# A hybrid attention and convolution layer on eight cores: running sums and masks on pairs of key blocks, one f32 product per head, a divided output product and a new order

## What was changed

- *Masks on pairs*: `k` handles key blocks b and b + 1 in one instruction; it waits for both exponentials. The `pt` buffers are one tile with 8 places instead of 6.
- *Sums on pairs*: the sum becomes an item of its own, `r`, which adds two blocks [128, 2, 512] to one accumulator of the same shape. It waits for the second exponential (or the pair's mask) and for the sum of the pair ahead.
- *One f32 product*: a new first step of `oe` adds the accumulator's halves on VectorE; then one product by ones follows instead of two.
- *Output product of window 3 in two halves*: `wc` does the 4 convolution chunks and adds them to x from within attention; `wo` of window 3 has the 4 attention chunks alone. Its x lies in places of its own (`x1z`, `x1y`, over buffers that are done by then), and SP asks for it once `wo` of window 2 is done.
- *Rope on POOL*: four products of which two cover both halves, instead of six.
- *Order made anew*: step costs, a factor per engine (`PACE`), handicaps and limits of the flows are changed. Four loads (`posk`, `invf`, `gkr`, `wkv`) move behind the x loads of the second window, and the identity and `w_ukv` ahead of the query positions. `n1` and `pT` get other places; the second quarter of the key angles (`trk` 1) waits for the own blocks' end. Counted in the list, all 16 key groups now end before tile 140, and the output work of windows 0 to 2 stands between tiles 370 and 500.

```diff
-NPT = 6
+NPT = 8
+PACE = {PE: 0.97, ACT: 0.92, DVE: 0.95, POOL: 1.0}
-        "oe": [{ACT: 0.6, PE: 2.2}, {ACT: 0.6, PE: 0.22}, {ACT: 0.64}, ADD, ADD],
+        "oe": [{ACT: 0.6, DVE: 0.69}, {PE: 1.1}, {ACT: 0.6, PE: 0.22}, {ACT: 0.64}, ADD, ADD],
+        "wc": [{PE: 0.88}, ADD],
...
-    keys = [Flow([("trk", q, 0) for q in range(4)], 1, 1.0), Flow([("kv", G, 0) for G in range(NG)], 3, 0.3, 2)]
+    keys = [Flow([("trk", q, 0) for q in range(4)], 1, 1.0), Flow([("kv", G, 0) for G in range(NG)], 3, 0.14, 2)]
...
-    outputs = [Flow([("epw", 0, 0)], 1),
+    outputs = [Flow([("epw", 0, 0)], 1), Flow([("wc", 3, d) for d in range(8)], 2, 0.61),
                Flow([x for m in range(NM) for x in [("wo", m, d) for d in range(8)] + [("rn", m, 0)] +
-                     [("pg", m, d) for d in range(8)]], 3)]
+                     [("pg", m, d) for d in range(8)]], 4, -0.1)]
...
-    pt = [A("pt%d" % i, [128, 512], BF16) for i in range(NPT)]
-    racc = [A("racc%d" % i, [128, 512], F32) for i in range(4)]
+    pt = A("pt", [128, NPT, 512], BF16)
+    racc = [A("racc%d" % i, [128, 2, 512], F32) for i in range(2)]
...
         def load_x1(m):
+            if m == 3:
+                sp.wait_ge(*on("wo", 2, 7))
+                sp.dma_start(out=x1z[:], in_=D["x_resT"][m, :, 0:6, :]).then_inc(*dma("x1in", m))
+                sp.dma_start(out=x1y[:], in_=D["x_resT"][m, :, 6:8, :]).then_inc(*dma("x1in_y"))
+                return
...
-            elif kind == "oe" and st == 0:
+            elif kind == "oe" and st == 1:
                 evacuated(pe, "rs", a, b)
-                pe.wait_ge(*on("racc", a, tile_no(a, b, key_blocks(a) - 1)))
-                for i in range(2):
-                    ins = pe.matmul(bank("rs", a, b)[:, :], lhsT=ones_f[:], rhs=racc[2 * (b % 2) + i][:],
-                                    start=i == 0, stop=i == 1)
-                ins.then_inc(*sig("rs", a, b))
+                pe.wait_ge(*on("rtot", a, b))
+                pe.matmul(bank("rs", a, b)[:, :], lhsT=ones_f[:], rhs=racc[b % 2][:, 0, :], start=True,
+                          stop=True).then_inc(*sig("rs", a, b))
...
+            elif kind == "wc" and st == 0:
+                evacuated(pe, "wc", a, b)
+                for c in range(4):
+                    ins = pe.matmul(bank("wc", a, b)[:, :], lhsT=w_o[:, 4 + c, 128 * b:128 * b + 128],
+                                    rhs=ycT[:, a, c, :], start=c == 0, stop=c == 3)
+                ins.then_inc(*sig("wc", a, b))
...
-            elif kind == "v":
+            elif kind == "r":
                 h, kb = head_of(a, b), block_of(a, b)
                 c0 = c0_of(a, kb)
-                rc, ptb = racc[2 * (h % 2) + kb % 2], pt[b % NPT]
-                dve.wait_ge(*on("pm" if kb >= 16 * a else "pt", a, b))
+                sums, two = racc[h % 2], pt[:, b % NPT:b % NPT + 2, c0:512]
+                if kb >= 16 * a:
+                    dve.wait_ge(*on("pm", a, b))
+                else:
+                    dve.wait_ge(*on("pt", a, b + 1))
...
                     dve.wait_ge(*on("racc", a, b - 2))
-                    tt(rc[:, c0:512], rc[:, c0:512], ptb[:, c0:512], ALU.add).then_inc(*sig("racc", a, b))
-            elif kind == "oe" and st == 3:
+                    tt(sums[:, :, c0:512], sums[:, :, c0:512], two, ALU.add).then_inc(*sig("racc", a, b))
+            elif kind == "oe" and st == 0:
+                dve.wait_ge(*on("racc", a, tile_no(a, b, key_blocks(a) - 2)))
+                tt(racc[b % 2][:, 0, :], racc[b % 2][:, 0, :], racc[b % 2][:, 1, :], ALU.add).then_inc(
+                    *sig("rtot", a, b))
...
-                    tt(ra[:, :, 0:32], krg[:, :, 0:32], cK, ALU.mult)
-                    tt(ra[:, :, 32:64], krg[:, :, 32:64], cK, ALU.mult)
+                    tt(halves(ra), halves(krg), bc(cK, 2, 2), ALU.mult)
...
-                pool.wait_ge(*on("pt", a, b))
-                edge = pt[b % NPT][:, c0:c0 + 128]
-                tt(edge, edge, maskb[:, (c0 // 128 % 2) * 4 + r % 4, :], ALU.mult).then_inc(*sig("pm", a, b))
+                pool.wait_ge(*on("pt", a, b + 1))
+                edge = pt[:, b % NPT:b % NPT + 2, c0:c0 + 128]
+                mask = (c0 // 128 % 2) * 4 + r % 4
+                tt(edge, edge, maskb[:, mask:mask + 2, :], ALU.mult).then_inc(*sig("pm", a, b))
```

More of the change, by code:

```diff
@@ L143, with amount @@
         "wo": [{PE: 0.88}, {PE: 0.88}, ADD, {ACT: 0.63}],
+        "wc": [{PE: 0.88}, ADD],
         "rn": [{PE: 1.75}, {ACT: 0.6}, {ACT: 0.64}] + [ROW] * 8,
         "pg": [{PE: 0.88}, {PE: 0.88}, {ACT: 0.6}, {ACT: 0.63}, {ACT: 0.63, PE: 0.45}, ADD, ADD, {}],
-        "s": [{}], "e": [{}], "k": [{POOL: 0.6}], "v": [{}]}
+        "s": [{}], "e": [{}], "k": [{POOL: 0.75}], "v": [{}], "r": [{}]}
 STEPS = {kind: len(work) for kind, work in WORK.items()}
 def work(item, st):
+    return {engine: n * PACE[engine] for engine, n in amount(item, st).items()}
+def amount(item, st):
     kind, m, it = item
-    if kind not in ("s", "e", "v"):
+    if kind == "wo" and m == 3 and st == 1:
+        return {}
+    if kind not in ("s", "e", "v", "r"):
         return WORK[kind][st]
     n = (512 - c0_of(m, block_of(m, it))) / 512.0
-    return {"s": {PE: 0.44 * n}, "e": {ACT: 0.26 + 0.43 * n}, "v": {PE: 0.22 * n, DVE: 0.17 + 0.53 * n}}[kind]
+    return {"s": {PE: 0.44 * n}, "e": {ACT: 0.26 + 0.43 * n}, "v": {PE: 0.22 * n}, "r": {DVE: 0.17 + 1.06 * n}}[kind]
 TAKES = {("uk", 0): lambda a, b: [("uk", a, b)],
@@ L368, in needed @@
         if m == 1:
-            after((("kvs", 0, 0), 0))
+            after((("kvs", 0, 0), 0), *[last(x) for x in (("q", 3, 3), ("za", 3, 3), ("cv", 3, 3), ("cn", 3, 0))])
         elif m >= 2:
@@ L395, in needed @@
             after((("epw", 0, 0), 0), last(("yn", m, 0)), (("e", 2, FIRST_TILE[3] - 1), 0))
-        elif st == 2:
+            if m == 3:
+                after(last(("wc", 3, b)))
+        elif st == 2 and m < 3:
             after((("pg", m - 1, 7), 7))
+        elif st == 3 and m == 3:
+            after((("pg", 2, 7), 1))
+    elif kind == "wc":
+        after((("wo", 2, 7), 1))
     elif kind == "rn" and st == 0:
@@ L437, in loads @@
             self.land(("wo", 0, 0), end, 14 * LOAD)
-        elif kind == "pg" and b == 7 and st == 6 and a + 1 < NM:
+        elif kind == "pg" and b == 7 and st == 6 and a + 2 < NM:
             self.x1 = end + 2 * LOAD
+        elif step == (("wo", 2, 7), 1):
+            self.land(("wc", 3, 0), end, 2 * LOAD, 1)
     def land(self, item, at, n, st=0):
@@ L511, in plan @@
     tiles = [(m, tile_no(m, h, kb)) for m in range(NM) for h in range(4) for kb in range(key_blocks(m))]
-    attention = [Flow([("s", m, it) for m, it in tiles], 1, 0.3), Flow([("e", m, it) for m, it in tiles], 1, 0.3),
-                 Flow([("k", m, it) for m, it in tiles if block_of(m, it) >= 16 * m], 1),
-                 Flow([("v", m, it) for m, it in tiles], 1, 0.3)]
-    outputs = [Flow([("epw", 0, 0)], 1),
+    attention = [Flow([("s", m, it) for m, it in tiles], 1, 0.32), Flow([("e", m, it) for m, it in tiles], 1, 0.32),
+                 Flow([("k", m, it) for m, it in tiles if block_of(m, it) >= 16 * m and it % 2 == 0], 1),
+                 Flow([("r", m, it) for m, it in tiles if it % 2 == 0], 1, 0.16),
+                 Flow([("v", m, it) for m, it in tiles], 1, 0.32)]
@@ L703, in build_once @@
     trig = [trig0, A("trig1", [128, 2, 16, 32], F32)]
+    end = pos[0]
+    pos[0] = kreg + 32768 + 12288
     n1 = A("n1", [128, 1024], I32)
+    pos[0] = end
     assert pos[0] <= xreg, (pos[0], xreg)
@@ L712, in build_once @@
     w_pl = A("s_w_pl", [128, 2, 1024], BF16)
+    end = pos[0]
+    pos[0] = trig_reg
     pT = A("pT", [128, 2, 512], BF16)
+    pos[0] = end
     rb2 = A("rb2", [128, 512], F32)
```

132 lines of the change are left out of this document (84 added, 48 removed).

## The computation

```python
proj = rms_norm(x, g_in) @ w_in            # -> c_q, c_kv, k_pe, z_a, cb, cc, cx, z_c
q  = (rms_norm(c_q, g_cq) @ w_uq)          # 4 heads, 128 plain + 64 rotary
kv = (rms_norm(c_kv, g_ckv) @ w_ukv)       # 4 heads, 128 key + 128 value
q, k = rms_norm(q, g_q), rms_norm(k, g_k)  # k has the rotary part k_pe, shared by heads
o_attn = causal softmax attention (rope on the rotary parts)
y_attn = rms_norm(o_attn * silu(z_a), g_oa)
y_conv = rms_norm(cb * conv3(cc * cx) * silu(z_c), g_oc)
x = x + concat([y_attn, y_conv]) @ w_o
out = x + sigmoid(rms_norm(x, g_pl) @ w_plg) * (p @ w_pl)
```

## The kernel as it stood

| | us |
|---|---|
| median of 3 runs | 1033.7 (1033.52 to 1091.4) |
| the profiled execution | 1032.76 |
| its span, first to last instruction, slowest core | 1031.2 |
| spans of the eight cores | 1025.2 to 1031.2 |

### Its profile

The page is one execution under the profiler, slowest core; times in us unless marked ns, Lnnn a source line. Parts: engine busy times, 40 slices in busy tenths (PEclk is TensorE's granted clock), DMA queues, the critical chain, the costliest instruction groups (busy, mean ns, idle before and its releaser), DMA issues.

```text
span 1031.2 us, 21725 instructions; the slowest of 8 cores (1025.2 to 1031.2 us)
## 1 busy us (share of the span) xinstructions
PE 893.0 (87%) x5260; PEld 468.7 (45%) x5260; DVE 768.0 (74%) x1274; ACT 734.6 (71%) x1380; POOL 261.9 (25%) x443
## 2 busy tenths in 40 slices
PE   0788978898867898889879999999999999999977
PEld 0245635464546555444535554443444444444323
DVE  0779674656866887898969688998869769769635
ACT  2275773755765778888778788899778868768635
POOL 3000000000076683556524252430404003003100
PEclk9999998999989899999989899999999999999988
DMA  9972012006174432202250000290000140140142
GB/s 210 187 146 61 1 33 52 1 1 95 29 124 79 65 64 43 43 1 42 43 123 3 1 2 2 39 157 1 1 2 1 62 113 2 54 121 2 51 123 82
DMA packets 16391, 58.35 MB, mean 57 GB/s; under 512 B 2448, under 2 KB 2576, under 8 KB 13328
## 3 DMA queue, kind: packets, MB, share of 16 engines
q0 software_dynamic: 5328, 29.13, 18.0%
q1 hardware_dynamic: 10944, 27.83, 8.8%
HBM read 77.70 MB, written 8.39 MB: 83 GB/s over the span
## 4 chain that ended last, share of the span: by engine, by line
PE 56%; issue 11%; ACT 11%; DVE 11%; DMA 5%; POOL 3%; SPq 1%; ACTq 1%; DVEq 1%; POOLq 0%
PE bk L942 8%; PE bk L795 8%; PE bk L952 8%; PE bk L944 8%; ACT pt L1187 5%; PE bk L806 4%; PE bk L981 3%; DMA x<-x_resT 3%; PE bk L1000 3%; PE bk L900 3%; PE bk L958 3%; POOL pt L1510 3%; DVE racc L1237 2%; PE bk L901 2%; DMA idf<-ident 2%
## 5 line engine op out<-in xcount | busy, mean ns | idle before, releaser
L1187 ACT ACTIVATE pt<-bk,rstdk 128x512 bf16<-128x512 f32 (+3 forms) x640 | 369.1, 626 | 62.1 <-PE bk L944 36.3
L1237 DVE TENSOR_TENSOR racc<-racc,pt 128x512 f32<-128x512 f32 (+3 forms) x608 | 376.4, 673 | 41.4 <-ACT pt L1187 20.8
L942 PE MATMUL bk<-QpT,KcT 128*128 128x512 bf16 (+3 forms) x640 | 224.5, 354 | 14.8 <-ACT pt L1187 11.8
L1510 POOL TENSOR_TENSOR pt<-pt,maskb 128x128 bf16<-128x128 bf16 x256 | 154.7, 628 | 315.8 <-ACT pt L1187 315.1
L952 PE MATMUL bk<-pt,Vp 128*128 128x512 bf16 (+3 forms) x640 | 211.5, 350 | 16.2 <-POOL pt L1510 14.9
L944 PE MATMUL bk<-QrT,KrT 128*128 128x512 bf16 (+3 forms) x640 | 224.5, 354 | 0.0
L942 PEld LDWEIGHTS bk<-QpT,KcT 128*128 128x128 bf16 x640 | 62.9, 98 | 95.3 <-issue 51.9
L952 PEld LDWEIGHTS bk<-pt,Vp 128*128 128x128 bf16 x640 | 62.1, 98 | 96.1 <-issue 48.1
L900 PE MATMUL bk<-w_kv,xk 128*128 128x192 bf16 x512 | 79.3, 252 | 4.8 <-ACT cst L1138 2.7
L944 PEld LDWEIGHTS bk<-QrT,KrT 128*128 128x128 bf16 x640 | 63.3, 99 | 42.6 <-issue 0.7
L1513 POOL DMA_DIRECT2D xk<-x_kvT x16 | 9.9, 622 | 267.8 <-PE bk L795 221.7
...
## 6 DMA issues: line engine op xcount, KB each, us to landing
...
posq_i<-pos_own SPq DMA_DIRECT2D x1, 1024.0 KB, 11.2
wo_za<-w_za POOLq DMA_DIRECT2D x2, 512.0 KB, 30.5
```

What stands on the lines that cost most here:

```text
L942: pe.matmul(ps[:, c0:512], lhsT=KcT[:, kb * 128:(kb + 1) * 128], rhs=QpT[a][:, h, c0:512], start=True, stop=False)
L1187: act.activation(out=pt[b % NPT][:, c0:512], in_=bank("S", a, b)[:, c0:512], func=AF.Exp, scale=rstdk[:, kb, h:h + 1], bias=0.0).then_inc( ...
L1237: return dve.tensor_tensor(out=out_, in0=a, in1=b, op=op)
L1510: return pool.tensor_tensor(out=out_, in0=a, in1=b, op=op)
```

## Measured

New time over old: 0.9754, so faster.

The changed kernel takes 1008.5 us against 1033.6 before: a ratio of 0.9754 (95% interval 0.974 to 0.9769). The prediction was 988 with a range of 957 to 1014: the time lies inside the range, but 25 us came where 45 were forecast. The profiled execution took 1006.2 us.

A forecast was written before the change was run, and what follows sets the result against it. PE was taken to pace full-width score tiles and POOL's masks the masked end of a head. Terms -22 - 5 - 40 - 7 + 11 + 18 = -45 took 1032.8 to 988 us, range 957 to 1014.

The forecast's parts named there:

- End, -22: End of the program: less work left behind attention's last sum, x asked for long before; minus 22 us (18 to 24).
- Start, -5: Start of the program: identity lands ahead of the position load, so PE begins earlier; -5 us (0 to -8).
- Masks on pairs, -40: Masked end of each head: 8 POOL instructions instead of 16 shorten it from 11.06 to 7.5 us; -40 us (0 to -57).
- Sums on pairs, +11: VectorE sums in attention: chained pairs cost 1.33 us against 1.22, plus an add per head; +11 us (0 to +26).
- One f32 product, -7: Each head's closing product by ones on PE: one instead of two saves 0.94 us; -7 us (0 to -15).
- Moved in, +18: Window 2's gate stage and the convolution half now stand inside attention and cost PE time; +18 us (+10 to +25).
- Key groups, 0: All 16 key groups before tile 140 at 15.4 us each, later stretches freed; 0 us (-20 to +30).
- stall: Rival: key groups packed into the first 140 tiles may not keep 15.4 us each, so not faster; chance 0.12.
- VectorE paces everywhere: Rival: sums, extra add and moved gate work keep VectorE full, only end and start are won; 1006 us, chance 0.15.
- Cheap sums: Rival: a pair's add costs less than PE's 1.296 us even in a chain, so PE paces; 957 us, chance 0.18.
- The signs named for a failure on the whole: A window-2 head still over 33 us, or window 2's gate stage costing more than 25 us in its new place.

The follow-up runs named there:

- no_wc: Changed kernel with window 3's output product whole at the end and its x loaded into the other windows' buffer, list planned again: 1016.2 us, ratio 0.9811.
- old_flows: Changed kernel with the planner's handicaps, limits and factors per engine as before the change: 1036.0 us, ratio 1.0016.
- old_start: Changed kernel with SP's first loads in the order of before the change: 1017.5 us, ratio 0.983.
- pe_mask: Changed kernel with masks off POOL: PE adds an additive mask to the scores ahead of the exponential, list planned again; 985.3 us, ratio 0.9522.
- single_masks: Changed kernel with one mask instruction per key block instead of one per pair, list planned again: 1011.0 us, ratio 0.9762.
- two_chains: Changed kernel with each pair's sum as two independent adds of 128x512 on the two halves: 1014.1 us, ratio 0.9802.
- two_f32: Changed kernel with two products by ones per head and no add of the accumulator's halves on VectorE: 1013.9 us, ratio 0.9794.
- pool_dummy: pe_mask plus an unused POOL product of the old mask's shape behind each pair of masked exponentials: 1010.6 us, ratio 0.9764.

## Review

### Why the prediction was right, and where it was wrong

- **End, -22: right** (-21.6), and in each of its pieces. Undone singly, the half of the output product makes the end 8.2 us longer (no_wc) and the order 13.6 (old_flows).
- **Start, -5: right in its number** (-5.6; squares' products at 17.5 us for "near 20"), with some luck. Without the new loads the start is 7.7 us longer (old_start, 298.9); with them and the old handicaps it takes 305.8 us, 9.0 more than before. So the order of the steps counts here as much as the loads, and the prediction had put it at nothing, "8 to either side".
- **Masks on pairs, -40: the step that failed.** The prediction read from the earlier trace rows that POOL's masks pace the masked end, took their 11.06 us for POOL's own time, and priced the pair mask at 0.75 us and VectorE's pairs at 1.23 to 0.44, from rows in which the one ran without the other. Each price is about right alone (0.67; 1.23, 1.01, 0.72, 0.46 in pe_mask). Side by side they are not, and the forecast put them side by side: the stretch became 10.3 us long and not 7.5, and single_masks puts the gain at 1 us. The trace of before had a sign of it. All sums of 384 columns have masks beside them, and they took longer (749 ns) than those of 512 (710):

```profile
L1237 DVE TENSOR_TENSOR racc<-racc,pt 128x384 f32<-128x384 f32 x64 | 45.1, 749 | 4.3 <-POOL pt L1510 4.3
```

- **Sums on pairs, +11: wrong in sign.** The chain is as forecast: the row below is five sums of the changed kernel, (6.54 - 1.23)/4 = 1.33 us apart. With it the heads can be rebuilt: 24 full pairs x 1.33 + 10.3 + 0.79 = 43.0 us for a head of window 3, measured 43.06 and 42.80 (copies at 866.08, 909.14, 951.94). What failed is the price of the alternative, 2 x 0.608 everywhere: this holds where sums follow one another, as in the earlier trace rows. Two adds everywhere make the kernel 5 us slower; that the loss lies beside the key groups is argued from the marks of two_chains. The Trainium skill's rule (VectorE: DVE Perf Modes, The TRN2 errata), weighed and set aside in the prediction, was right in sign: a fixed cost per instruction is saved by pairs. Its 19 us are more than the 5 that the run shows.

```profile
617.37 6.54 DVE L1294 TENSOR_TENSOR racc<-racc,pt 128x1024 f32<-128x1024 f32 x5
```

- **One f32 product, -7, against its add** (16 x 0.79 x 0.58 = 7 of the +11): 0 in sum, measured -4.
- **Moved in, +18: right.** One head of window 3 holds the whole gate stage of window 2, in the window of the gate products alone (length, PE):

```profile
805.00:866.00 61.00, 14.95 (x64) 6.11 (x64) 1.00 0.16 55
```

It takes 61.1 us where the next ones take 43.0: 18.1. It also holds 16 products of the convolution half; in no_wc, without them, it takes 60.4. The last two heads carry 16 products of the convolution half and are no longer than the sum above: hidden, as forecast.
- **Key groups, 0: right in the sum.** The last key product is at 480.5 us (forecast 500, stall from 545), so that rival falls.
- **The rivals.** "VectorE paces everywhere" gave 1006 and the same account: attention as long as before, start and end won. It had 0.15. Its reason was another one, though: the sums, the extra add and the moved work were to fill VectorE; by two_chains and two_f32 pairs and add save time, and by pool_dummy it is POOL's products that hold VectorE up. That its number is near is luck as to the cause. "Cheap sums" falls with the 1.33 us.
- The signs named for a failure on the whole (33 us per head, 25 for the gate stage) were too wide: a head takes 32.3 and 32.6 us, against 33.9 and 32.7 in the earlier trace rows, and the gate stage 18.1. The sharp one was the masked stretch, 7.5 forecast, 10.3 measured.

The differences of the runs need not add up to the whole: each part was undone singly, and the list was planned again for most.
